# Gate matrices of a recurrent group: three rounded products in place of an fp32 product

## The chip, the cores and the metric

The kernel runs on one core of a Trainium2 chip. The metric is device time in microseconds of one execution of the whole program; lower is better. TensorE (PE) multiplies matrices into eight PSUM banks, ScalarE (ACT) and VectorE (DVE) work on rows of up to 128 partitions, GpSimd (POOL) does some elementwise work, and SyncE (SP) issues most of the transfers. Each engine runs its own queue in order; semaphores tie the queues together.

## The reference, cut to what matters

One layer of a hybrid decoder. All input columns come from one projection; three head groups read them; one output projection mixes the groups. The change touches group A, the recurrent one, whose 1024 channels are eight tiles of 128:

```
rg_u, rg_buf_new = _causal_conv(rg_x, rg_buf, rg_conv_w, rg_conv_b)     # width 4
ub = u.reshape(bsz, seqlen, RG_BLOCKS, RG_BLOCK_W)                      # 8 blocks of 128
r = sigmoid(einsum('blki,kij->blkj', ub, w_a) + b_a)
i = sigmoid(einsum('blki,kij->blkj', ub, w_i) + b_i)
log_a = -RG_C * r * softplus(-lam)
a = exp(log_a)
bterm = sqrt(-expm1(2.0 * log_a)) * (i * u)
h = scan(h -> a * h + bterm);   rg_out = h * silu(rg_gate)
```

Inputs are fp32: a prompt of 1024 tokens and 8 samples of 4 tokens, 1056 columns in all; with the convolution's history between the samples a row is 1080 wide.

## The kernel before, in words

The kernel passes through phases with a barrier after each: R (the recurrent group), O0 (its share of the output projection), then the state-space group, attention and their projections. At the end of phase R every engine that takes part drains and waits for the others (`end_phase`), and SP waits too before it loads what O0 needs.

Large projections are not done in fp32. Both operands are split into a rounded part and a remainder (`hi`, `lo`, type F32R), and `split_product` issues three matmuls: hi by hi, hi by lo, lo by hi. ACT makes the rounded part with a copy; DVE or POOL makes the remainder with a subtraction.

Phase R goes through the eight channel tiles, i = 0 to 7. For each tile:

- PE projects the x columns of the tile (unit 2i) and then its gate columns (unit 2i+1), each as three thirds of 352 columns; a third is eight `split_product` calls, so a unit is 72 matmuls. They lie in banks 0 to 5.
- ACT waits for `gate_mixed` of the tile before, since `r_xpad` is also scratch for it, then copies the three x thirds into `r_xpad` (`evac_padded`, L971 to L974), splits a streamed weight unit (`hi_units`, L958), and takes the tanh of the gate thirds (`gate_thirds`, L981).
- DVE convolves `r_xpad` into `r_u` in four steps of 1080 columns (`convolve`, L1270 and L1273), signals `rg_conv`, and multiplies the gate thirds (`gate_thirds`, L1294).
- PE multiplies `r_u` by the two 128x128 gate matrices in `r_w`, in fp32, in three thirds of 360 columns: six products, L681. The two matrices write bank 6 and bank 7. Each product signals `rg_gates`; a product of the next third into the same bank waits for the tanh that reads it (`rg_tanh`).
- ACT takes those tanhs into `r_th` and `r_v` (L1077), one for each product, each waiting for its own product; then exp, tanh, square (L1083 to L1087) and, after DVE's L1423, a square root (L1089).
- DVE finishes: three elementwise steps, the scan (L1432), and the product with the gate into `mix` (L1436, L1437), which signals `gate_mixed`.

PE goes straight on to the projections of tile i+1 once it has issued the gate products of tile i. SP waits for `rg_gates` of tile i-2 before it loads the gate matrices of tile i and the next two streamed units.

Of the kernel before, what the change touches and what calls it, by code (L numbers as in the profile page):

```python
# [23 lines left out]
F32 = mybir.dt.float32  # L24
F32R = mybir.dt.float32r
ALU = mybir.AluOpType
ACT = mybir.ActivationFunctionType
AX = mybir.AxisListType

P = 128  # L30
# [7 lines left out]
K1 = 3  # L38
PADW = K1 + SEQ + NB * (K1 + DS)
CV = PADW - K1  # L40
# [28 lines left out]
J_RG = 0  # L69
# [44 lines left out]
def hybrid_step(nc, A, O):  # L114
    with ExitStack() as top:
        def sem(name):
            return top.enter_context(nc.semaphore(name))

        def sb(stack, name, shape, dt=F32):
            return stack.enter_context(nc.sbuf_tensor(name, shape, dt))  # L120
# [10 lines left out]
        bank = top.enter_context(nc.psum_tensor("bank", [P, 8, 512], F32))  # L131
# [19 lines left out]
        with ExitStack() as c:  # L151
            d_w = sb(c, "d_w", [P, NT * NH])
            d_wh = sb(c, "d_wh", [P, NT * NH], F32R)
            d_wl = sb(c, "d_wl", [P, NT * NH], F32R)
            r_par = sb(c, "r_par", [P, NT, 8])
            r_der = sb(c, "r_der", [P, 3, NT])
            r_tmp = sb(c, "r_tmp", [P, 4, NT])
            r_state = sb(c, "r_state", [P, NT, NB * K1])
            r_h0 = sb(c, "r_h0", [P, NT, NB])
            r_w = sb(c, "r_w", [P, 2, 2 * P])  # L160
            r_xpad = sb(c, "r_xpad", [P, PADW + 1])
            r_u = sb(c, "r_u", [P, PADW + 1])
            r_th = sb(c, "r_th", [P, PADW + 1])
            r_v = sb(c, "r_v", [P, PADW + 1])
            r_a = sb(c, "r_a", [P, PADW + 1])
            r_t = sb(c, "r_t", [P, PADW + 1])
            r_g = sb(c, "r_g", [P, T])
            r_edge = sb(c, "r_edge", [P, NT, 27])
            r_last = sb(c, "r_last", [P, NT, 9])
# [100 lines left out]
        rpar_in, rpar_ready = sem("rpar_in"), sem("rpar_ready")  # L270
        rw_in = [sem("rw_in0"), sem("rw_in1")]
        rg_conv = sem("rg_conv")
        rg_gates, rg_tanh = sem("rg_gates"), sem("rg_tanh")
        rg_decay = sem("rg_decay")
        rg_s, rg_root = sem("rg_s"), sem("rg_root")
# [126 lines left out]
        def _(sp):  # L402
# [19 lines left out]
            load_units(2, RAW)  # L422
            for i in range(NT):
                if i >= 2:
                    sp.wait_ge(rg_gates, 6 * (i - 1))
                sp.dma_start(r_w[:, i % 2, :], A["w_rg"][i].rearrange("p a c -> p (a c)")).then_inc(rw_in[i % 2], 16)
                load_units(2 * i + RAW, 2 * i + 2 + RAW)
            load_units(2 * NT + RAW, U_ORG + AHEAD)
# [135 lines left out]
        def _(pe):  # L564
            mm = nc.tensor.matmul
# [98 lines left out]
            for i in range(NT):  # L664
                def x_bank_free(c):
                    if i:
                        pe.wait_ge(proj_evac, 3 * (i - 1) + c + 1)

                def g_bank_free(c):
                    if i:  # L670
                        pe.wait_ge(gate_used, 3 * (i - 1) + c + 1)
                project_unit(J_RG + 2 * i, U_RG + 2 * i, x_bank_free)
                project_unit(J_RG + 2 * i + 1, U_RG + 2 * i + 1, g_bank_free)
                pe.wait_ge(rg_conv, i + 1)
                pe.wait_ge(rw_in[i % 2], 16 * (i // 2 + 1))
                for c in range(3):
                    cols = slice(K1 + c * (CV // 3), K1 + (c + 1) * (CV // 3))
                    for w in range(2):
                        if 3 * i + c:
                            pe.wait_ge(rg_tanh, 2 * (3 * i + c) - 1 + w)  # L680
                        mm(bank[:, 6 + w, 0:CV // 3], r_w[:, i % 2, w * P:(w + 1) * P], r_u[:, cols],  # L681
                           start=True, stop=True).then_inc(rg_gates, 1)

            pe.wait_ge(d_lo, 1)
            pe.wait_ge(proj_evac, 3 * NT)
# [140 lines left out]
            for k in range(NT):  # L826
# [8 lines left out]
                for i in range(2):  # L835
                    n = U_Z + 3 * k + 1 + i
# [110 lines left out]
        def _(act):  # L947
            own = Steps(act, act_step)
            fn = nc.scalar.activation
# [24 lines left out]
                    fn(padded_samples(dst)[:, :, K1:], src[:, LP:CW].rearrange("p (b i) -> p b i", i=DS),  # L974
                       ACT.Copy).then_inc(proj_evac, 1)

            def gate_thirds(j, dst):

                for c in range(3):
                    act.wait_ge(proj_ready, 3 * j + c + 1)  # L980
                    fn(dst[:, CW * c:CW * c + CW], bank[:, 3 * (j % 2) + c, 0:CW], ACT.Tanh, scale=0.5).then_inc(gate_tanh, 1)  # L981

# [83 lines left out]
            for i in range(NT):  # L1066
                if i:
                    act.wait_ge(gate_mixed, i)
                for c in range(3):
                    evac_padded(J_RG + 2 * i, c, r_xpad)  # L1070
                hi_units(2 * i + 5)
                gate_thirds(J_RG + 2 * i + 1, r_g)
                for c in range(3):
                    cols = slice(K1 + c * (CV // 3), K1 + (c + 1) * (CV // 3))
                    for w, dst in ((0, r_th), (1, r_v)):
                        act.wait_ge(rg_gates, 6 * i + 2 * c + w + 1)
                        fn(dst[:, cols], bank[:, 6 + w, 0:CV // 3], ACT.Tanh, scale=0.5,  # L1077
                           bias=r_der[:, 1 + w, i:i + 1]).then_inc(rg_tanh, 1)
                hi_units(2 * i + 6)
                act.wait_ge(rg_tanh, 6 * i + 6)  # L1080
                cols = slice(K1, K1 + CV)
                cp = r_der[:, 0, i:i + 1]
                own.did(fn(r_a[:, cols], r_th[:, cols], ACT.Exp, scale=cp, bias=cp))  # L1083
                fn(r_t[:, cols], r_th[:, cols], ACT.Tanh, scale=cp, bias=cp).then_inc(rg_decay, 1)
                own.settle()
                act.wait_ge(rg_conv, i + 1)
                fn(r_xpad[:, cols], r_a[:, cols], ACT.Square).then_inc(rg_decay, 1)  # L1087
                act.wait_ge(rg_s, i + 1)
                fn(r_xpad[:, cols], r_t[:, cols], ACT.Sqrt, scale=-0.25).then_inc(rg_root, 1)  # L1089
# [32 lines left out]
            for k in range(XBC):  # L1122
# [5 lines left out]
                for i, cols in enumerate(conv_parts(k)):  # L1128
# [3 lines left out]
                    cols = slice(K1 + cols.start, K1 + cols.stop)  # L1132
# [112 lines left out]
        def _(dve):  # L1245
# [37 lines left out]
            def fill_history(dst, state):  # L1283
                own.did(copy(padded_samples(dst)[:, :, 0:K1], state.rearrange("p (b j) -> p b j", j=K1)))

            def gate_thirds(j, n, buf, kept=None):

                for c in range(3):
                    dve.wait_ge(gate_tanh, 3 * n + c + 1)
                    cols = slice(CW * c, CW * c + CW)  # L1290
                    if c == 2 and kept is not None:
                        own.did(stt(kept, buf[:, SEQ:T], 1.0, bank[:, 3 * (j % 2) + c, LP:CW], ALU.add, ALU.mult))
                        cols = slice(CW * c, SEQ)
                    stt(buf[:, cols], buf[:, cols], 1.0, bank[:, 3 * (j % 2) + c, 0:cols.stop - cols.start], ALU.add,  # L1294
                        ALU.mult).then_inc(gate_used, 1)
                dve.wait_ge(gate_used, 3 * n + 3)
# [109 lines left out]
            z, e, w, lw = (r_tmp[:, i, :] for i in range(4))  # L1406
# [4 lines left out]
            for i in range(NT):  # L1411
                fill_history(r_xpad, r_state[:, i, :])
                own.settle()
                dve.wait_ge(proj_evac, 3 * i + 3)
                edges(r_edge[:, i, :], r_xpad)
                convolve(r_xpad, r_u, lambda k: r_par[:, i, k:k + 1], r_par[:, i, 4:5], rg_conv)
                gate_thirds(J_RG + 2 * i + 1, i, r_g)
                dve.wait_ge(rg_conv, i + 1)
                dve.wait_ge(rg_tanh, 6 * i + 6)
                cols = slice(K1, K1 + CV)  # L1420
                own.did(stt(r_v[:, cols], r_v[:, cols], 1.0, r_u[:, cols], ALU.add, ALU.mult))
                dve.wait_ge(rg_decay, 2 * i + 2)
                stt(r_t[:, cols], r_xpad[:, cols], 1.0, r_t[:, cols], ALU.add, ALU.mult).then_inc(rg_s, 1)  # L1423
                dve.wait_ge(rg_root, i + 1)
                own.settle()
                own.did(tt_(r_v[:, cols], r_v[:, cols], r_xpad[:, cols], ALU.mult))

                own.did(nc.vector.memset(padded_samples(r_a)[:, :, K1 - 1:K1], 0.0))
                own.settle()
                own.did(copy(padded_samples(r_v)[:, :, K1 - 1:K1], r_h0[:, i, :].unsqueeze(2)))  # L1430
                own.settle()
                own.did(nc.vector.tensor_tensor_scan(r_th[:, cols], r_a[:, cols], r_v[:, cols], 0.0, ALU.mult, ALU.add))  # L1432
                own.settle()
                copy(r_last[:, i, 0:1], r_th[:, K1 + SEQ - 1:K1 + SEQ])
                copy(r_last[:, i, 1:9].unsqueeze(2), padded_samples(r_th)[:, :, K1 + DS - 1:K1 + DS])
                stt(mix[:, i, 0:SEQ], r_th[:, K1:K1 + SEQ], 0.5, r_g[:, 0:SEQ], ALU.mult, ALU.mult)  # L1436
                stt(sample(mix[:, i, :]), padded_samples(r_th)[:, :, K1:], 0.5, sample(r_g), ALU.mult,  # L1437
                    ALU.mult).then_inc(gate_mixed, 1)
# [329 lines left out]
```

## Time and profile before

| | |
|---|---|
| three runs, median (lowest, highest) | 1356.53 us (1354.88, 1357.49) |
| span of the profiled execution | 1357.3 us |
| PE busy, share of the span | 1285.6 us, 95% |
| DVE, ACT, POOL busy | 661.6, 408.3, 339.9 us |
| L681 (fp32 gate products) | 96 matmul records, 36.9 us busy |

The profiled execution has no separate time beside its span; the span lies 0.8 us above the median of the runs. An fp32 product of one bank appears as two weight loads (PEld) and two matmuls (PE). A matmul's duration in the records includes the time its last column needs to leave the array, so back-to-back matmuls overlap; what one costs in a stream is the distance between starts. PEclk is the granted TensorE clock, 1.00 for 2.4 GHz and 0.50 for 1.2 GHz.

### The profile page before, as it was taken

The numbers are of one execution on the slowest core, as the hardware profiler recorded it, in microseconds if no ns is written. First come the engines' busy times: TensorE is split into PE (matmuls) and PEld (weight loads), VectorE is DVE, ScalarE is ACT, GpSimd is POOL, SyncE is SP. The second block draws the span as 40 slices with busy tenths as digits, with TensorE's granted clock in tenths as the row PEclk, the third lists the DMA queues.
The fourth block names the chain that finished last, engine by engine and source line by source line (L and its number), as shares of the span: only waits on it lengthen the run. The fifth ranks groups of instructions, "written<-read, shape, count | busy, mean of one in ns | idle before, by whom it ended". The sixth has DMA issues, their size and how long they took to land.

```text
span 1357.3 us, 17368 instructions
## 1 busy us (share of the span) xinstructions
PE 1285.6 (95%) x7337; PEld 1128.9 (83%) x7337; DVE 661.6 (49%) x870; ACT 408.3 (30%) x625; POOL 339.9 (25%) x180
## 2 busy tenths in 40 slices
PE   7999999798999979999999989999999999999994
PEld 7789998576899977777799978789997779998773
DVE  6656665565377784777533343641003331213388
ACT  6465546432222222111143332212212221112220
POOL 2121212011222223333266550203220001112057
PEclk9899999898999995888899998999999999998997
DMA  7111110324211110111242234424102221234233
GB/s 258 35 47 59 36 51 1 123 89 132 89 48 47 47 33 35 60 50 47 77 141 94 93 116 138 136 83 153 43 10 93 94 78 47 98 136 160 67 130 136
DMA packets 37373, 115.77 MB, mean 85 GB/s; under 512 B 5152, under 2 KB 7088, under 8 KB 34736
## 3 DMA queue, kind: packets, MB, share of 16 engines
q1 hardware_dynamic: 22752, 83.34, 17.8%
q10 hardware_dynamic: 14544, 31.33, 7.1%
q8 instruction: 58, 0.95, 0.3%
q14 instruction: 19, 0.16, 0.0%
HBM read 92.38 MB, written 22.27 MB: 84 GB/s over the span
## 4 chain that ended last, share of the span: by engine, by line
PE 85%; DVE 6%; ACT 3%; POOL 2%; issue 1%; SPq 1%; DMA 1%; DVEq 0%; ACTq 0%
PE bank L568 21%; PE bank L569 20%; PE bank L570 20%; PE bank L878 2%; PE bank L901 2%; PE bank L681 2%; PE bank L891 2%; PE bank L783 2%; PE bank L917 2%; PE bank L777 2%; PE bank L748 2%; PE bank L790 1%; PE bank L752 1%; DVE c_y L1273 1%; PE bank L731 1%
## 5 line engine op out<-in xcount | busy, mean ns | idle before, releaser
L496 POOL TENSOR_TENSOR wlo<-wraw,whi 128x1024 fp32r<-128x1024 f32 x87 | 223.8, 2578 | 886.2 <-ACT whi L958 885.6
L568 PE MATMUL bank<-xh,whi 128*128 128x352 f32 x1248 | 410.5, 329 | 11.6 <-DVE wlo L1300 8.3
L570 PE MATMUL bank<-xh,wlo 128*128 128x352 f32 x1248 | 400.9, 321 | 0.0
L569 PE MATMUL bank<-xl,whi 128*128 128x352 f32 x1248 | 400.8, 321 | 0.0
L568 PEld LDWEIGHTS bank<-xh,whi 128*128 128x128 f32 x1248 | 235.0, 188 | 14.5 <-DVE wlo L1300 8.3
L569 PEld LDWEIGHTS bank<-xl,whi 128*128 128x128 f32 x1248 | 235.5, 189 | 0.9
L570 PEld LDWEIGHTS bank<-xh,wlo 128*128 128x128 f32 x1248 | 234.5, 188 | 0.0
L568 PE MATMUL bank<-whi,o_mh 128*128 128x512 f32 x384 | 157.1, 409 | 21.2 <-DVE o_ml L1316 10.3
L569 PE MATMUL bank<-wlo,o_mh 128*128 128x512 f32 x384 | 155.4, 405 | 0.0
L570 PE MATMUL bank<-whi,o_ml 128*128 128x512 f32 x384 | 155.0, 404 | 0.0
L958 ACT ACTIVATE whi<-wraw 128x1024 fp32r<-128x1024 f32 x92 | 96.1, 1056 | 75.8 <-DMA wraw<-in_w_stream 59.5
L568 PEld LDWEIGHTS bank<-whi,o_mh 128*128 128x128 f32 x384 | 75.1, 195 | 42.6 <-DVE o_ml L1319 11.5
L1030 ACT ACTIVATE o_mh<-mix 128x1024 fp32r<-128x1024 f32 (+2 forms) x54 | 52.5, 973 | 187.3 <-PE bank L570 171.9
L570 PEld LDWEIGHTS bank<-whi,o_ml 128*128 128x128 f32 x384 | 74.8, 195 | 17.6
L569 PEld LDWEIGHTS bank<-wlo,o_mh 128*128 128x128 f32 x384 | 74.9, 195 | 16.8
L1319 DVE TENSOR_TENSOR o_ml<-mix,o_mh 128x1024 fp32r<-128x1024 f32 (+1 forms) x48 | 68.0, 1418 | 19.5 <-ACT o_mh L1030 19.5
L1273 DVE SCALAR_TENSOR_TENSOR c_y<-c_xpad,c_par,c_y 128x1080 f32<-128x1080 f32 (+2 forms) x39 | 73.8, 1892 | 1.4
L1294 DVE SCALAR_TENSOR_TENSOR z_t<-z_t,bank 128x352 f32<-128x352 f32 x24 | 12.3, 520 | 80.0 <-ACT z_t L981 80.0
L1273 DVE SCALAR_TENSOR_TENSOR r_u<-r_xpad,r_par,r_u 128x1080 f32<-128x1080 f32 x24 | 48.9, 2036 | 0.8
L1294 DVE SCALAR_TENSOR_TENSOR a_row<-a_row,bank 128x352 f32<-128x352 f32 (+1 forms) x24 | 12.2, 507 | 64.5 <-ACT a_row L981 64.5
L1639 DVE COPY b_q<-mix 128x256 f32<-128x256 f32 x1 | 0.3, 294 | 86.5 <-ACT mix L964 86.5
L681 PE MATMUL bank<-r_u,r_w 128*128 128x360 f32 x96 | 36.9, 510 | 5.0 <-DVE r_u L1273 4.3
(250 smaller groups left out, 1712.7 us busy)
## 6 DMA issues: line engine op xcount, KB each, us to landing
wraw<-in_w_stream SPq DMA_DIRECT2D x92, 512.0 KB, 3.7
partial<-o_part ACTq DMA_DIRECT2D x40, 256.0 KB, 2.0
b_kv<-in_cache_k SPq DMA_DIRECT2D x8, 1024.0 KB, 4.8
b_kv<-in_cache_v SPq DMA_DIRECT2D x8, 1024.0 KB, 4.8
o_part<-partial ACTq DMA_DIRECT2D x24, 256.0 KB, 3.4
mix<-in_xT SPq DMA_DIRECT2D x8, 528.0 KB, 7.6
o_part<-in_x_tok ACTq DMA_DIRECT2D x16, 256.0 KB, 3.2
wraw<-in_h0T SPq DMA_DIRECT2D x8, 512.0 KB, 3.5
```

Of the source, the lines that this page charges most:

```text
L496: nc.gpsimd.tensor_tensor(wlo[:, n % SLOTS, :], wraw[:, n % RAW, :], whi[:, n % SLOTS, :].bitcast(F32), ALU.subtract).then_inc(lo_done, 1)
L568: mm(out, lh, rh, start=first, stop=False)
L569: mm(out, lh, rl, start=False, stop=False)
L570: return mm(out, ll, rh, start=False, stop=last)
L681: mm(bank[:, 6 + w, 0:CV // 3], r_w[:, i % 2, w * P:(w + 1) * P], r_u[:, cols], start=True, stop=True).then_inc(rg_gates, 1)
L748: mm(bank[0:q, 2 + b, h * q:(h + 1) * q], s_sel[:, h0 + h, 0:1].to_broadcast([48, q]), s_acs[:, tk], start=(h == 0), stop=False, skip_grou ...
L777: mm(bank[:, 4, t * Q:(t + 1) * Q], k_h[:, (4 * g + t) * P:(4 * g + t + 1) * P], bc[:, 2 + g, tt * P:tt * P + Q], start=True, stop=True)
L783: last = mm(bank[r:r + HD, 5, (h // 2) * q:(h // 2 + 1) * q], k_xs[0:q, g, h, :], decayed[:, h, :], start=True, stop=True)
L958: fn(whi[:, n % SLOTS, :], wraw[:, n % RAW, :], ACT.Copy).then_inc(hi_done, 1)
L1030: fn(mh[:, n % 2, first:, 0:m], mix[:, first:, n % NTT * P:n % NTT * P + m], ACT.Copy).then_inc(mix_hi, 1)
L1273: last = stt(o, src[:, part.start + k:part.stop + k], w(k), o, ALU.mult, ALU.add)
L1319: tt_(o_ml[s][:, n % 2, first:, :] if m == P else mh[:, n % 2, :, ST:2 * ST], mix[:, first:, n % NTT * P:n % NTT * P + m], mh[:, n % 2, fi ...
```

## The change

The gate products of L681 become three F32R products each. What that adds and moves:

- New buffers: `r_wh`, `r_wl` for the split gate matrices (two slots), and `r_uh`, `r_ul` for the split convolved input. `r_uh` and `r_ul` share their memory with `r_v` and `r_th`.
- ACT copies `r_w` to `r_wh` (256 columns) after `hi_units(2 * i + 5)`, and copies `r_u` to `r_uh` (1080 columns) between its second and third gate tanh, after `rg_conv`.
- DVE subtracts to make `r_wl` right after the convolution, then does the first two gate thirds, then makes `r_ul` in three thirds of 360 columns, then the last gate third.
- PE waits for `u_lo` of each third and issues `split_product` for each of the two matrices.
- ACT's gate tanhs wait for both products of a third, no longer for one each, because they write over the memory that the products read.
- SP's wait before it reloads `r_w` is now for `rw_lo`.

```diff
             r_w = sb(c, "r_w", [P, 2, 2 * P])
+            r_wh = sb(c, "r_wh", [P, 2, 2 * P], F32R)
+            r_wl = sb(c, "r_wl", [P, 2, 2 * P], F32R)
             r_xpad = sb(c, "r_xpad", [P, PADW + 1])
             r_u = sb(c, "r_u", [P, PADW + 1])
+            with ExitStack() as halves:
+                r_uh = sb(halves, "r_uh", [P, PADW + 1], F32R)
+                r_ul = sb(halves, "r_ul", [P, PADW + 1], F32R)
+            r_v = sb(c, "r_v", [P, PADW + 1])
             r_th = sb(c, "r_th", [P, PADW + 1])
-            r_v = sb(c, "r_v", [P, PADW + 1])
...
                 if i >= 2:
-                    sp.wait_ge(rg_gates, 6 * (i - 1))
+                    sp.wait_ge(rw_lo, i - 1)
...
-                pe.wait_ge(rg_conv, i + 1)
-                pe.wait_ge(rw_in[i % 2], 16 * (i // 2 + 1))
                 for c in range(3):
                     cols = slice(K1 + c * (CV // 3), K1 + (c + 1) * (CV // 3))
+                    pe.wait_ge(u_lo, 3 * i + c + 1)
                     for w in range(2):
                         if 3 * i + c:
                             pe.wait_ge(rg_tanh, 2 * (3 * i + c) - 1 + w)
-                        mm(bank[:, 6 + w, 0:CV // 3], r_w[:, i % 2, w * P:(w + 1) * P], r_u[:, cols],
-                           start=True, stop=True).then_inc(rg_gates, 1)
+                        wc = slice(w * P, (w + 1) * P)
+                        split_product(bank[:, 6 + w, 0:CV // 3], r_wh[:, i % 2, wc], r_wl[:, i % 2, wc],
+                                      r_uh[:, cols], r_ul[:, cols], True, True).then_inc(rg_gates, 1)
...
-                gate_thirds(J_RG + 2 * i + 1, r_g)
+                if i >= 2:
+                    act.wait_ge(rg_gates, 6 * (i - 1))
+                act.wait_ge(rw_in[i % 2], 16 * (i // 2 + 1))
+                fn(r_wh[:, i % 2, :], r_w[:, i % 2, :], ACT.Copy).then_inc(rw_hi, 1)
+
+                def gate_input_hi():
+                    act.wait_ge(rg_conv, i + 1)
+                    fn(r_uh[:, K1:K1 + CV], r_u[:, K1:K1 + CV], ACT.Copy).then_inc(u_hi, 1)
+                gate_thirds(J_RG + 2 * i + 1, r_g, gate_input_hi)
...
-                        act.wait_ge(rg_gates, 6 * i + 2 * c + w + 1)
+                        act.wait_ge(rg_gates, 6 * i + 2 * c + 2)
...
-                gate_thirds(J_RG + 2 * i + 1, i, r_g)
+                dve.wait_ge(rw_hi, i + 1)
+                tt_(r_wl[:, i % 2, :], r_w[:, i % 2, :], r_wh[:, i % 2, :].bitcast(F32), ALU.subtract).then_inc(rw_lo, 1)
+
+                def gate_input_lo():
+                    dve.wait_ge(u_hi, i + 1)
+                    dve.wait_ge(rg_conv, i + 1)
+                    for c in range(3):
+                        cols = slice(K1 + c * (CV // 3), K1 + (c + 1) * (CV // 3))
+                        tt_(r_ul[:, cols], r_u[:, cols], r_uh[:, cols].bitcast(F32), ALU.subtract).then_inc(u_lo, 1)
+                gate_thirds(J_RG + 2 * i + 1, i, r_g, before_last=gate_input_lo)
```

`gate_thirds` on ACT and DVE gets an argument `before_last`, called before the third with c == 2.

## Rows read from the trace of the kernel before

**Rows 1.** The page, part 4: shares of the chain that ended last.

```profile
PE 85%; DVE 6%; ACT 3%; POOL 2%; issue 1%; SPq 1%; DMA 1%; DVEq 0%; ACTq 0%
```

**Rows 2.** Tile 1's gates, then projections: us, busy PE PEld DVE ACT POOL, PEclk, DMA.

```profile
66.39:70.51 4.12, 4.03 (x15) 1.92 (x14) 0.52 (x1) 2.81 (x6) 0.00 (x0) 1.00 0.00 0
70.51:93.55 23.04, 23.04 (x146) 22.93 (x145) 15.98 (x19) 12.10 (x16) 5.06 (x2) 1.00 0.16 53
```

**Rows 3.** Timeline, PEld, tile 1: start us, us, instruction [idle before].

```profile
66.39 0.96 PEld L681 LDWEIGHTS bank<-r_u,r_w 128*128 128x128 f32 x4
67.97 0.30 PEld L681 LDWEIGHTS bank<-r_u,r_w 128*128 128x128 f32 x2 [0.62 <-ACT r_th L1077]
...
70.09 0.30 PEld L681 LDWEIGHTS bank<-r_u,r_w 128*128 128x128 f32 x2 [0.31 <-ACT r_v L1077]
...
70.81 0.19 PEld L569 LDWEIGHTS bank<-xl,whi 128*128 128x128 f32 x1
...
93.55 0.96 PEld L681 LDWEIGHTS bank<-r_u,r_w 128*128 128x128 f32 x4
```

**Rows 4.** Timeline, ACT, tile 1 and the start of tile 2.

```profile
66.75 0.46 ACT L981 ACTIVATE r_g<-bank 128x352 f32<-128x352 f32 x1 [3.35 <-PE bank L570]
67.35 0.56 ACT L1077 ACTIVATE r_th<-bank,r_der 128x360 f32<-128x360 f32 x1
67.96 0.56 ACT L1077 ACTIVATE r_v<-bank,r_der 128x360 f32<-128x360 f32 x1
68.88 0.56 ACT L1077 ACTIVATE r_th<-bank,r_der 128x360 f32<-128x360 f32 x1 [0.36 <-PE bank L681]
...
71.01 0.56 ACT L1077 ACTIVATE r_v<-bank,r_der 128x360 f32<-128x360 f32 x1
...
83.85 0.82 ACT L971 ACTIVATE r_xpad<-bank 128x352 f32<-128x352 f32 x2 [5.53 <-DVE mix L1437]
```

**Rows 5.** Timeline, DVE and POOL, tile 1 and the convolution's end in tile 2.

```profile
65.16 0.95 DVE L1294 SCALAR_TENSOR_TENSOR r_g<-r_g,bank 128x352 f32<-128x352 f32 x2
...
72.59 2.66 POOL L496 TENSOR_TENSOR wlo<-wraw,whi 128x1024 fp32r<-128x1024 f32 x1 [11.25 <-ACT whi L958]
...
92.33 0.94 DVE L1294 SCALAR_TENSOR_TENSOR r_g<-r_g,bank 128x352 f32<-128x352 f32 x2
```

**Rows 6.** Groups by line and shape, 0 to 260 us: busy, mean ns.

```profile
L1087 ACT ACTIVATE r_xpad<-r_a 128x1080 f32<-128x1080 f32 x8 | 8.7, 1093 | 0.0
L1319 DVE TENSOR_TENSOR o_ml<-mix,o_mh 128x768 fp32r<-128x768 f32 x1 | 1.0, 957 | 0.2 <-ACT o_mh L1030 0.2
L1316 DVE TENSOR_TENSOR o_ml<-mix,o_mh 128x256 fp32r<-128x256 f32 x1 | 0.4, 427 | 1.0 <-ACT o_mh L1029 1.0
```

**Rows 7.** Timelines, tile 0: PEld, then ACT's first and last gate tanh.

```profile
37.20 0.50 PEld L681 LDWEIGHTS bank<-r_u,r_w 128*128 128x128 f32 x2 [4.62 <-DVE r_u L1273]
...
38.81 0.56 ACT L1077 ACTIVATE r_th<-bank,r_der 128x360 f32<-128x360 f32 x1 [5.43 <-PE bank L681]
...
43.85 0.56 ACT L1077 ACTIVATE r_v<-bank,r_der 128x360 f32<-128x360 f32 x1 [0.36 <-PE bank L681]
```

**Rows 8.** Stretches around tile 0's gates and around idle PE; columns as in rows 2.

```profile
37.20:41.90 4.70, 4.69 (x8) 2.49 (x9) 1.37 (x3) 1.68 (x3) 0.00 (x0) 0.50 0.00 0
245.60:248.30 2.70, 0.00 (x0) 0.00 (x0) 1.60 (x3) 1.01 (x2) 0.00 (x0) 1.00 0.20 43
254.10:256.80 2.70, 0.00 (x0) 0.00 (x0) 0.97 (x1) 2.58 (x3) 1.94 (x1) 1.00 0.93 348
257.30:260.30 3.00, 1.95 (x5) 1.56 (x6) 2.73 (x3) 0.51 (x3) 0.00 (x0) 0.50 0.60 193
```

**Rows 9.** The chain that ended last, after tile 7's last gate product.

```profile
235.38 1.28 ACT r_a L1083
...
249.70 4.00 DMA wraw<-in_w_stream
```

**Rows 10.** Waits of the transfer queue, 0 to 260 us: us, times, longest.

```profile
SPq L426 <- PE bank L681: 130.5, 6, 22.5
```

More of the change, by code:

```diff
@@ L272, in hybrid_step @@
         rg_conv = sem("rg_conv")
+        rw_hi, rw_lo, u_hi, u_lo = sem("rw_hi"), sem("rw_lo"), sem("u_hi"), sem("u_lo")
         rg_gates, rg_tanh = sem("rg_gates"), sem("rg_tanh")
@@ L975, in evac_padded, with gate_thirds @@
                        ACT.Copy).then_inc(proj_evac, 1)
-            def gate_thirds(j, dst):
+            def gate_thirds(j, dst, before_last=lambda: None):
                 for c in range(3):
+                    if c == 2:
+                        before_last()
                     act.wait_ge(proj_ready, 3 * j + c + 1)
@@ L1284, in fill_history, with gate_thirds @@
                 own.did(copy(padded_samples(dst)[:, :, 0:K1], state.rearrange("p (b j) -> p b j", j=K1)))
-            def gate_thirds(j, n, buf, kept=None):
+            def gate_thirds(j, n, buf, kept=None, before_last=lambda: None):
                 for c in range(3):
+                    if c == 2:
+                        before_last()
                     dve.wait_ge(gate_tanh, 3 * n + c + 1)
```

## The prediction

> **What bounds the kernel now.** I read the page first: the chain that ended last is 85% PE [rows 1], so work taken off PE should count. Then I looked at the phase the change lies in. In phase R one channel tile takes 27.16 us, from PE's first gate load at 66.39 to the next at 93.55 [rows 3]. Of it 23.04 us are projections at a granted clock of 1.00, 146 matmul records without a hole, so one every 0.158 us, and 4.12 us are the gate products [rows 2]. PE is therefore what sets the tile's period, but by how much must be read from the timelines of ACT and DVE, for they too form a loop through the tile: gate tanhs, exp to square root, scan, `mix`, copy into `r_xpad`, convolution, and back to the gate products. ACT's copy into `r_xpad` waits on DVE's `mix`, not on PE (the row at 83.85) [rows 4]. The convolution ends at 65.16, when DVE takes its next instruction [rows 5], and PE comes to the gates at 66.39. The loop's slack is 1.23 us a tile. Anything longer that is put into the loop lengthens every tile.
>
> **What is removed on PE.** An fp32 product of 360 columns costs 0.60 us: the last one's load starts at 70.09, and the projection's second load, which starts with its first matmul, at 70.81 [rows 3]; 0.12 to 0.13 of that 0.72 is the load before the first column moves. Three rounded products cost 3 x 0.158 x 360/352 = 0.485 us [rows 2]. Six a tile: 3.60 becomes 2.91, a gain of 0.69 us a tile if only PE counted. The Trainium skill ("FP8 and Floating Point Precision", TensorE Precision Notes) counts a true fp32 product as four passes; by that, three passes are 0.45 us and the gain 0.90 us a tile. The sum here uses 0.485.
>
> **Tanh after both products.** Before, ACT's tanh of matrix 0 runs while PE does matrix 1. Thirds follow each other at 68.88 - 67.35 = 1.53 us: 0.56 tanh, 0.06 to PE's load at 67.97, then 0.91 for load-in, product and drain [rows 3, 4]. Now the first tanh also waits for matrix 1, whose product may start only when the second tanh of the third before has freed bank 7. From the start of a third's first tanh: second tanh ends at 0.61 + 0.56 = 1.17; load 0.05 later; 0.13 load-in; 0.485 product; 0.16 drain (a 0.32 us record less its 0.158 spacing); 0.02 to ACT. That is 2.01 us, 0.48 more than now. From PE's first load (call it G): 0.13 + 6 x 0.162 + 0.16 + 0.02 = 1.28 to the first tanh, then 2 x 2.01, then 1.17 to the end of the last tanh: 6.47 us. Before it is 71.57 - 66.39 = 5.18 [rows 3, 4]. So the gate section becomes 1.29 us longer in the loop although PE's work in it shrinks. PE alone resumes projecting at about G + 5.1 instead of G + 4.3.
>
> The Trainium skill ("TensorE: Matmul & The Clock Gate", the architectural detail on the array) says that PE can pull weight loads ahead of running matmuls. If the waiting products' loads went early, a third would be some 0.13 us shorter twice, and seven tiles about 3.6 us. The trace speaks against it: the load itself sits idle 0.62 us until `r_th` is written (its row at 67.97) [rows 3].
>
> **Splitting the convolved input.** All of this lies between the convolution's end (call it C) and G, where now only 0.05 us need lie. On DVE: the weight remainder, 256 columns, 0.43 us [rows 6], of which 0.09 overlaps the next, so 0.34; two gate thirds, 0.86 (0.95 less overlap) [rows 5]; so DVE is ready for `r_ul` at C + 1.20. On ACT: idle then (its last gate tanh waits 3.35 us for PE [rows 4]), so the 1080-column copy starts at C + 0.13 and takes 1.09 [rows 6], C + 1.26 with the signal. Then the first third of `r_ul`: 360 columns between the rows of 256 (427 ns) and 768 (957 ns) [rows 6] give 0.535 us, and 0.06 to PE. G = C + 1.86. The other two thirds follow at 0.45 us each, before PE wants them. DVE waits for `u_hi` with the last gate third queued behind; that third is wanted only at `mix`. These prices hold with POOL idle, which it is: it had been idle 11.25 us before 72.59 [rows 5]. If the 1080-column copy cost as much as 1.28 or `r_ul` as little as 0.43 (the 256-column row), G - C would be 2.05 or 1.75.
>
> **The new period.** The rest of the loop, last tanh's end to the convolution's end, is 92.33 - 71.57 = 20.76 us [rows 4, 5], and nothing in it changes. ACT's weight copy (about 0.4 us) comes before gate tanhs that DVE reads only after the convolution. 6.47 + 20.76 + 1.86 = 29.09 us against 27.16: 1.93 us a tile. PE's own round would be 5.1 + 22.75 = 27.9, so PE, not the loop, now has slack: about 1.2 us idle in front of each gate section. Seven rounds: 13.5 us.
>
> **Tile 0.** PE has been waiting 4.62 us for the convolution, and its gate products run at 0.50 [rows 7, 8]. G moves from 37.20 to 39.0 by the same split. At half clock a matmul takes 0.30; six take 1.8, with load-in and drain 2.2 (the row of now: 38.81 - 37.20 = 1.61 with 1.2 of product, so 0.4). First tanh 41.2; a third every 0.57 + 0.05 + 2.2 = 2.82; last tanh ends at 41.2 + 5.64 + 1.17 = 48.0 against 44.41 [rows 7]: 3.6 us. I let the clock stay at half here, since PE has gaps where before it was busy without any (4.69 of 4.70 us [rows 8]); with a rise midway it would be some 2.5.
>
> **SP and the rest.** SP waits 130.5 us for `rg_gates` in six waits [rows 10]; `rw_lo` comes some 5 us earlier. Both the gate matrices and the streamed units are then loaded earlier, still a whole tile ahead of use: nothing gained or lost. Phase R ends through ACT, DVE and a transfer that SP may issue only after the barrier [rows 9], so the delay of tile 7's last tanh is passed on whole: no later slack takes it up.
>
> **The clock.** In the gate section PE will stream 2.9 us in 5.1, after 1.2 us idle. The rows do not settle whether 1.00 is kept. It was kept through 2.70 us of idleness at 245.60, and again idle at 254.10, but there it had fallen to 0.50 by 257.30 [rows 8]. If it falls in a tile, a third takes up to 2.82 instead of 2.01 and the first tanh comes up to 0.9 later: 0 to 2.5 us a tile, 0 to 17.5 in seven. I take 2 us in all, one or two tiles hit.
>
> **Sum** against the span: 1357.3 + 3.6 + 13.5 + 2.0 = 1376.4. The span lies 0.8 above the median of the runs, so 1375.6.
>
> **Rivals.**
> 1. *PE's work is all that counts* (faster). Eight tiles save 0.69 us: 5.5, so 1351. For it: 85% of the chain is PE, and PE has no hole in its projections. Against: it needs the splits and both tanhs hidden, that is under 1.23 us added to the loop, while the additions are 1.29 + 1.8. It decides from the point where the loop's additions, tanh order and split together, stay under 1.23. 3%. By the skill's four passes it would be 1349.
> 2. *Only one of the two additions shows.* If the first gate product need not wait for the split (or its wait is as short as 0.6 us), PE's round of about 27.9 to 28.4 us rules: 0.8 to 1.2 a tile, with tile 0 1363 to 1369. For it: PE arrives 1.23 us after C anyway. Against: the loop's sum. 10%.
> 3. *The clock falls in most tiles.* 1.5 to 2.5 us more in each: 1384 to 1392. For it: the new idle time is of the size of a third of the section. 15%.
> 4. *No difference*, the wait for both products hidden by the copies: 2%.
>
> My own case has 70%, and its own range is 1370 to 1381. The range 1366 to 1388 leaves out rival 1, most of rival 4 and the ends of 2 and 3. A time is told from no change at about 0.2%, 2.7 us. Faster 0.03, same 0.02, slower 0.95.
>
> **What would show it.** Tile period from first gate load to first gate load: 29.1 us. First gate load 1.86 us after the convolution. `r_th` tanhs 2.0 us apart. PE idle about 1.2 us before each gate section, released by `r_ul`; matmuls of L568 to L570 in bank 6 and 7 at 0.162. Tile 0's last tanh at 48. PEclk by tile in the gate section tells rival 3. I am wrong if the period is under 28.5, if PE has no idle time before the gates, or if the phases after R differ from before by more than a microsecond.

## The result: 1.3% slower

The changed kernel takes 1373.9 us (median of 4 runs, 1372.53 to 1374.28); the kernel before, beside it, 1356.23 (1354.88 to 1357.49). The ratio is 1.0127, 95% interval 1.0113 to 1.0142. The prediction was 1375.6, range 1366 to 1388. The profiled execution has a span of 1370.7 us; that of the kernel before had 1357.3.

The page, part 4, shows the change of bound in one line, to set beside [rows 1]:

```profile
PE 75%; DVE 13%; ACT 5%; issue 2%; POOL 2%; SPq 1%; DMA 1%; DVEq 0%; ACTq 0%
```

Ten points of the chain left PE; seven went to DVE and two to ACT. PE is still busy 94% of the span (95% before), so its busy share alone would have told nothing.

Next the stretches of tile 1's projections with the wait behind them and of tile 2's gates (us, busy PE, PEld, DVE, ACT, POOL, PEclk, DMA), which answer to [rows 2]. The last row is tile 7's gates:

```profile
75.40:99.20 23.80, 23.09 (x146) 22.80 (x144) 16.86 (x22) 13.89 (x19) 5.06 (x2) 1.00 0.08 27
99.20:104.20 5.00, 3.50 (x18) 2.97 (x19) 1.28 (x3) 2.02 (x4) 0.00 (x0) 1.00 0.33 113
243.20:248.20 5.00, 3.50 (x18) 2.91 (x19) 1.28 (x3) 2.02 (x4) 0.00 (x0) 1.00 0.00 0
```

The projections now leave 0.71 us of the stretch empty, and the gate section is 5 us with 3.5 busy, where it was 4.12 with 4.03. The granted clock is 1.00 in all seven gate sections of tiles 1 to 7.

The timeline of PE at tile 2's gates (start, us, instruction [idle before, releaser]) shows the two kinds of hole:

```profile
99.22 0.43 PE L574 MATMUL bank<-r_uh,r_wh 128*128 128x360 f32 x1 [0.73 <-DVE r_ul L1443]
99.49 0.32 PE L575 MATMUL bank<-r_ul,r_wh 128*128 128x360 f32 x1
99.65 0.33 PE L576 MATMUL bank<-r_uh,r_wl 128*128 128x360 f32 x1
99.81 0.32 PE L574 MATMUL bank<-r_uh,r_wh 128*128 128x360 f32 x1
...
101.21 0.40 PE L574 MATMUL bank<-r_uh,r_wh 128*128 128x360 f32 x1 [0.74 <-ACT r_th L1093]
...
103.16 0.40 PE L574 MATMUL bank<-r_uh,r_wh 128*128 128x360 f32 x1 [0.74 <-ACT r_th L1093]
```

0.73 us for the remainder of the convolved input, and twice 0.74 for a tanh. The matmuls start 0.16 apart, as forecast, except the first behind a hole, which comes with its weight load: the next one starts 0.23 to 0.27 us after it. ACT's timeline in the same place answers to [rows 4]:

```profile
100.50 0.56 ACT L1093 ACTIVATE r_th<-bank,r_der 128x360 f32<-128x360 f32 x1 [1.51 <-PE bank L576]
100.96 0.55 ACT L1093 ACTIVATE r_v<-bank,r_der 128x360 f32<-128x360 f32 x1
102.45 0.56 ACT L1093 ACTIVATE r_th<-bank,r_der 128x360 f32<-128x360 f32 x1 [0.94 <-PE bank L576]
102.91 0.55 ACT L1093 ACTIVATE r_v<-bank,r_der 128x360 f32<-128x360 f32 x1
104.41 0.56 ACT L1093 ACTIVATE r_th<-bank,r_der 128x360 f32<-128x360 f32 x1 [0.94 <-PE bank L576]
104.87 0.55 ACT L1093 ACTIVATE r_v<-bank,r_der 128x360 f32<-128x360 f32 x1
...
129.30 0.56 ACT L1093 ACTIVATE r_th<-bank,r_der 128x360 f32<-128x360 f32 x1 [1.51 <-PE bank L576]
```

A third comes every 1.95 us instead of 1.53. And DVE's timeline between the convolution and the gates, against [rows 5]:

```profile
97.37 0.42 DVE L1436 TENSOR_TENSOR r_wl<-r_w,r_wh 128x256 fp32r<-128x256 f32 x1
97.71 0.95 DVE L1312 SCALAR_TENSOR_TENSOR r_g<-r_g,bank 128x352 f32<-128x352 f32 x2
98.63 1.42 DVE L1443 TENSOR_TENSOR r_ul<-r_u,r_uh 128x360 fp32r<-128x360 f32 x3
```

From the convolution's end at 97.37 to PE's first gate matmul at 99.22 pass 1.85 us.

The tile's period, between first gate tanhs of neighbouring tiles (129.30 - 100.50), is 28.80 us; it was 27.16.

Tile 0, ACT's timeline, answers to [rows 7]:

```profile
41.04 0.56 ACT L1093 ACTIVATE r_th<-bank,r_der 128x360 f32<-128x360 f32 x1 [2.53 <-PE bank L576]
...
43.92 0.56 ACT L1093 ACTIVATE r_th<-bank,r_der 128x360 f32<-128x360 f32 x1 [1.87 <-PE bank L576]
...
47.26 0.55 ACT L1093 ACTIVATE r_v<-bank,r_der 128x360 f32<-128x360 f32 x1
```

The last tanh begins at 47.26, against 43.85. Tile 7's last tanh, before (L1077) and after (L1093):

```profile
233.97 0.56 ACT L1077 ACTIVATE r_v<-bank,r_der 128x360 f32<-128x360 f32 x1
248.87 0.55 ACT L1093 ACTIVATE r_v<-bank,r_der 128x360 f32<-128x360 f32 x1
```

It begins 14.9 us later. The first copy of phase O0, which waits for the end of phase R, is later by the same (262.19 against 247.29). So the whole delay is there at the end of phase R. The phases behind it are the same program in both kernels; what they do to the time is taken up at the sum below.

### The profile page after: what moved, and what is told of

Same layout as the page of the kernel before. It is cut to its first block, busy times and chain, and to the rows that moved or that the text cites. A ratio compares the mean times of both kernels' runs of the same rounds, so it can differ in the third digit from the quotient of the medians.

```text
span 1370.7 us, 17541 instructions
## 1 busy us (share of the span) xinstructions
PE 1283.8 (94%) x7385; PEld 1138.2 (83%) x7385; DVE 675.1 (49%) x902; ACT 416.9 (30%) x641; POOL 339.9 (25%) x180
## 4 chain that ended last, share of the span: by engine, by line
PE 75%; DVE 13%; ACT 5%; issue 2%; POOL 2%; SPq 1%; DMA 1%; DVEq 0%; ACTq 0%
PE bank L574 19%; PE bank L575 18%; PE bank L576 18%; DVE r_u L1289 3%; PE bank L884 2%; PE bank L907 2%; PE bank L897 2%; PE bank L789 2%; PE bank L923 2%; PE bank L754 2%; PE bank L783 2%; PE bank L796 1%; DVE r_th L1459 1%; PE bank L758 1%; DVE c_y L1289 1%
## 5 line engine op out<-in xcount | busy, mean ns | idle before, releaser
L574 PE MATMUL bank<-xh,whi 128*128 128x352 f32 x1248 | 408.9, 328 | 11.5 <-DVE wlo L1318 8.2
L575 PE MATMUL bank<-xl,whi 128*128 128x352 f32 x1248 | 401.1, 321 | 0.0
L574 PEld LDWEIGHTS bank<-xh,whi 128*128 128x128 f32 x1248 | 235.3, 189 | 13.6 <-DVE wlo L1318 8.2
L575 PEld LDWEIGHTS bank<-xl,whi 128*128 128x128 f32 x1248 | 235.8, 189 | 0.1
L574 PE MATMUL bank<-whi,o_mh 128*128 128x512 f32 x384 | 157.7, 411 | 19.5 <-DVE o_ml L1334 10.7
L575 PE MATMUL bank<-wlo,o_mh 128*128 128x512 f32 x384 | 155.5, 405 | 0.0
L574 PEld LDWEIGHTS bank<-whi,o_mh 128*128 128x128 f32 x384 | 75.0, 195 | 41.0 <-issue 11.9
L575 PEld LDWEIGHTS bank<-wlo,o_mh 128*128 128x128 f32 x384 | 75.3, 196 | 17.1
L1149 ACT ACTIVATE c_t<-c_y 128x1080 f32<-128x1080 f32 (+2 forms) x13 | 13.5, 1037 | 89.4 <-DVE mix L1536 61.6
```

The costliest lines, as they stand in the source:

```text
L574: mm(out, lh, rh, start=first, stop=False)
L575: mm(out, lh, rl, start=False, stop=False)
```

## The experiments

For each run the table gives the tile's period and how much later than in the kernel before tile 7's last gate tanh begins (from the traces), and the ratio to runs of the kernel before that were made beside it.

| run | period, us | tile 7's last tanh, us | ratio (95% interval) |
|---|---|---|---|
| before | 27.16 | 0 | 1 |
| changed kernel | 28.80 | +14.9 | 1.0127 (1.0113 to 1.0142) |
| e1: a tanh for each product | 27.38 | +1.9 | 1.0015 (1.0002 to 1.0027) |
| e2: split first, in thirds | 28.27 | +11.6 | 1.0072 (1.0051 to 1.0094) |
| e3: both | 26.85 | -2.5 | 0.9984 (0.9974 to 0.9994) |
| e4: before, tanhs wait for both | 28.54 | +13.0 | 1.0107 (1.0092 to 1.0122) |
| e5: before, split alone | 27.86 | +5.7 | 1.0051 (1.0031 to 1.0070) |
| e6: changed, fp32 products | 29.51 | +21.9 | 1.0171 (1.0150 to 1.0193) |
| e7: changed, SP's old wait | 28.80 | +15.4 | 1.0120 (1.0101 to 1.0139) |
| e8: both, and more banks | 25.87 | -8.9 | 0.9940 (0.9928 to 0.9952) |
| e9: before, and more banks | 26.53 | -4.5 | 0.9970 (0.9958 to 0.9981) |

The theory: two costs lie in series on the loop through ACT and DVE, the tanhs that wait for both products and the split of the convolved input; PE's shorter products cannot pay for them. The rivals: only one of the two counts, or only PE's work does.

**e1, each tanh waits for its own product.** The halves share memory with `r_a` and `r_t`, which are written only after all six products:

```diff
+            r_v = sb(c, "r_v", [P, PADW + 1])
+            r_th = sb(c, "r_th", [P, PADW + 1])
             with ExitStack() as halves:
                 r_uh = sb(halves, "r_uh", [P, PADW + 1], F32R)
                 r_ul = sb(halves, "r_ul", [P, PADW + 1], F32R)
-            r_v = sb(c, "r_v", [P, PADW + 1])
-            r_th = sb(c, "r_th", [P, PADW + 1])
...
-                        act.wait_ge(rg_gates, 6 * i + 2 * c + 2)
+                        act.wait_ge(rg_gates, 6 * i + 2 * c + w + 1)
```

> The changed kernel, but r_uh and r_ul share memory with r_a and r_t instead of r_v and r_th, and each gate tanh waits for its own product again. Theory (the wait for both products and the split of the convolved input both lie on the loop through ACT and DVE): in the changed kernel a third's first tanh comes 1.95 us after the last one's; one product of three rounded matmuls (0.49 us) leaves that interval, so 1.46 us. The first tanh comes 0.49 earlier. Gate section in the loop 1.3 us shorter, period 27.5 us against 28.8, tile 0 (half clock) 2.2 us shorter: 11 us faster than the changed kernel, some 6 us slower than the kernel before. Rival, only the split of the input costs: nothing changes, 1373. Rival, only this wait costs: back to the time before, 1356, or a little under.

Measured: 1359.5 us against 1357.5 of the kernel before. The period is 27.38 us (27.5 expected); thirds follow at 1.46 us as expected. Tile 0's last tanh comes 3.1 us earlier than in the changed kernel (44.19 against 47.26), where 2.2 were expected: the granted clock went from 0.51 (42 to 43 us) to 1.00 (43 to 44 us) in its last third, as it had in the kernel before. The time is two us above the kernel before, where 6 were expected. The rival that only the split costs is out. The other (only this wait costs) expected the time of before or a little under; it was a little over, and the next run tells it apart.

**e2, the split first and in thirds.**

```diff
-                    fn(r_uh[:, K1:K1 + CV], r_u[:, K1:K1 + CV], ACT.Copy).then_inc(u_hi, 1)
+                    for c in range(3):
+                        cols = slice(K1 + c * (CV // 3), K1 + (c + 1) * (CV // 3))
+                        fn(r_uh[:, cols], r_u[:, cols], ACT.Copy).then_inc(u_hi, 1)
...
-                    dve.wait_ge(u_hi, i + 1)
                     dve.wait_ge(rg_conv, i + 1)
                     for c in range(3):
+                        dve.wait_ge(u_hi, 3 * i + c + 1)
...
-                gate_thirds(J_RG + 2 * i + 1, i, r_g, before_last=gate_input_lo)
+                gate_input_lo()
+                gate_thirds(J_RG + 2 * i + 1, i, r_g)
```

> The changed kernel, but ACT copies the convolved input in three thirds, and DVE makes the three remainders right after the weight remainder, before it multiplies any gate third. Theory: the first gate load comes 1.15 us after the convolution's end instead of 1.8, so 0.65 us less in the loop; PE's idle time before the gates (0.7 us) shrinks to nearly nothing; period 28.15 us; with tile 0 about 5 us faster than the changed kernel, 1369. Rival, only the wait for both products costs: PE just waits less, the time stays at 1373 to 1374.

Measured: 1368.5 us, period 28.27 (28.15 expected). PE's and DVE's timelines in tile 2, to compare with the ones above:

```profile
97.20 0.41 DVE L1438 TENSOR_TENSOR r_wl<-r_w,r_wh 128x256 fp32r<-128x256 f32 x1
97.92 1.42 DVE L1445 TENSOR_TENSOR r_ul<-r_u,r_uh 128x360 fp32r<-128x360 f32 x3 [0.31 <-ACT r_uh L1089]
98.51 0.43 PE L574 MATMUL bank<-r_uh,r_wh 128*128 128x360 f32 x1 [0.20 <-DVE r_ul L1445]
```

From the convolution's end to the first gate matmul now pass 1.31 us instead of 1.85 (1.15 were expected), and the period is 0.53 shorter. The rival in which PE just waits less is out: the 0.5 us came off the period, tile for tile.

**e3, both.**

> Both edits at once. Theory: the loop is 26.85 us, shorter than PE's own round of 22.75 us of projections and 4.2 us of gate section, so PE sets the period again, at 27.0 us, 0.15 less than before the change; tile 0 still loses some 0.5 us to the split. 15 us faster than the changed kernel, within 2 us of the kernel before: 1355 to 1357. If the two costs did not add (a single one bounding), this would equal the better of the two single edits, 1363.

Measured: 1355.8 us against 1357.5, ratio 0.9984, period 26.85. The two gains add (1.42 and 0.53 make 1.95, and the period fell by 1.95), and PE has no wait for `r_ul` left: tile 2's last projection matmul starts at 92.94 and the first gate matmul at 93.10. The loop is just as long, for the gate load at 93.01 comes 1.31 us behind the convolution's end at 91.70, as in e2; both bound the period here. This is the first kernel in which the rounded products show a gain over the kernel before, 0.31 us a tile.

**e4, the wait for both products alone**, in the kernel before with its fp32 products:

```diff
-                        act.wait_ge(rg_gates, 6 * i + 2 * c + w + 1)
+                        act.wait_ge(rg_gates, 6 * i + 2 * c + 2)
```

> The kernel before with one edit: each gate tanh waits for both fp32 products of its third. Theory: a third's first tanh follows the last one's after 2.1 us instead of 1.53; PE resumes projecting 1.15 us later in each tile, and PE is the bound here (the loop, 27.6 us, stays under PE's round of 28.3): about 8 us in seven tiles and 3 in tile 0 at half clock, 1367. Rival, the wait hides behind PE's products as the tanhs do now: 1356.

Measured: 1371.7 us, period 28.54. That is 1.38 us a tile, not 1.15, so 1367 was too low. 1.21 of it lie in the gate section (from its first load to the next projection's, 103.28 - 97.95 = 5.33 us against 97.67 - 93.55 = 4.12) and 0.17 in the projections, which have no hole; why those take longer is open. The mechanism is the one expected: PE is the bound, since the convolution of the next tile ends at 125.55 and PE comes to the gates at 126.49. The weight loads (PEld) of tile 2 show the hole that one wait opens:

```profile
97.95 0.96 PEld L681 LDWEIGHTS bank<-r_u,r_w 128*128 128x128 f32 x4
100.13 0.30 PEld L681 LDWEIGHTS bank<-r_u,r_w 128*128 128x128 f32 x2 [1.23 <-ACT r_th L1077]
...
102.26 0.30 PEld L681 LDWEIGHTS bank<-r_u,r_w 128*128 128x128 f32 x2 [1.23 <-ACT r_th L1077]
```

1.23 us before a load instead of 0.62 [rows 3], and thirds 2.13 us apart. In tile 0 the two stretches of this kernel read

```profile
38.00:42.00 4.00, 3.35 (x6) 1.49 (x6) 0.31 (x1) 1.01 (x2) 0.00 (x0) 0.50 0.00 0
42.00:46.00 4.00, 3.35 (x7) 1.49 (x6) 0.00 (x0) 1.01 (x2) 0.00 (x0) 0.50 0.00 0
```

where in the kernel before 38 to 42 is busy 4.00 at 0.50, and 42 to 46 has 0.99. In this kernel, with PE idle between the thirds, the clock is still at 0.50 when the third pair of products runs, and the last tanh of tile 0 comes 3.2 us later.

**e5, the split alone**, with fp32 products and a tanh for each (e1's memory and waits, SP's old wait); the products read the unsplit input, so the halves are made and not used:

```diff
-                        split_product(bank[:, 6 + w, 0:CV // 3], r_wh[:, i % 2, wc], r_wl[:, i % 2, wc],
-                                      r_uh[:, cols], r_ul[:, cols], True, True).then_inc(rg_gates, 1)
+                        mm(bank[:, 6 + w, 0:CV // 3], r_w[:, i % 2, wc], r_u[:, cols],
+                           start=True, stop=True).then_inc(rg_gates, 1)
```

> The fp32 products and a tanh wait for each product, as before the change, but all halves are made and PE waits for the remainder of each third (the products read the unsplit r_u and r_w, so the halves are made and not used). This prices the split alone. Theory: first gate load 1.8 us after the convolution instead of 1.23, the loop 27.75 us, PE waits about 0.6 us in each tile; tile 0 plus the rest 5 to 6 us slower than before, 1362. Rival, the additions hide behind PE: 1356 to 1357.

Measured: 1364.1 us, ratio 1.0051, period 27.86 (27.75 expected), PE waiting 0.58 us for `r_ul` in a tile. The split is not hidden behind PE.

**e6, fp32 products in the changed kernel.** The same edit of the products, made in the changed kernel (tanhs wait for both; SP's old wait).

> The changed kernel with fp32 products in place of the three rounded ones; the halves are made and waited for, and the tanhs wait for both products, but the products read the unsplit r_u and r_w. This prices the products alone, under the changed kernel's waits. Theory: two products of a third take 1.2 us instead of 0.97, three thirds in a row, so the loop is 0.6 to 0.7 us longer; tile 0 at half clock 1.8: 6 us slower than the changed kernel, 1380. Rival, PE work counts only where PE is the bound and here it is idle before the gates, so its products do not matter: 1374.

Measured: 1381.1 us against 1356.9; period 29.51, 0.71 more than the changed kernel, thirds 2.19 us apart instead of 1.95. So the rounded products do save time even where PE waits elsewhere: a third's two products stand in the loop in full, because both tanhs wait for them. The rival that they no longer matter is out. The Trainium skill ("FP8 and Floating Point Precision", TensorE Precision Notes) counts four passes for a true fp32 product; here six products cost 0.66 us more as fp32 than as three rounded ones (e9 against e8, below), where four passes against three of 0.162 us would be 0.97, an estimate from that page's count. By rows, an fp32 product takes 0.60 us, which is 0.150 a pass if there are four, and rounded matmuls start 0.162 apart.

**e7, SP's old wait.**

```diff
-                    sp.wait_ge(rw_lo, i - 1)
+                    sp.wait_ge(rg_gates, 6 * (i - 1))
```

> The changed kernel with SP's old wait on the gate products before it loads the next gate matrices. Theory: no difference, 1373 to 1375. Rival, the earlier loads collide with something or help: more than 2 us either way.

Measured: 1372.9 us, ratio 1.0120, the same period to 0.02 us. SP's wait changes nothing that these runs show. Tile 7's last tanh comes 0.5 us later than in the changed kernel, but so does tile 1's (76.58 against 76.07): the half microsecond arises once, between the gates of tiles 0 and 1, where the granted clock came back later (0.51 from 49 to 50 us, against 1.00), and not in the period.

**e8, no waits in the gate section.** e3, and the middle third's products go to banks 1 and 2:

```diff
                     if i:
                         pe.wait_ge(proj_evac, 3 * (i - 1) + c + 1)
+                        if c:
+                            pe.wait_ge(rg_tanh, 6 * (i - 1) + 2 + c)
...
-                        if 3 * i + c:
-                            pe.wait_ge(rg_tanh, 2 * (3 * i + c) - 1 + w)
+                        if c == 0 and i:
+                            pe.wait_ge(rg_tanh, 6 * i - 1 + w)
+                        if c == 1:
+                            pe.wait_ge(proj_evac, 3 * i + 3)
+                        if c == 2:
+                            pe.wait_ge(rg_tanh, 6 * i + 1 + w)
-                        split_product(bank[:, 6 + w, 0:CV // 3], r_wh[:, i % 2, wc], r_wl[:, i % 2, wc],
+                        split_product(bank[:, (1 if c == 1 else 6) + w, 0:CV // 3], r_wh[:, i % 2, wc], r_wl[:, i % 2, wc],
...
-                        fn(dst[:, cols], bank[:, 6 + w, 0:CV // 3], ACT.Tanh, scale=0.5,
+                        fn(dst[:, cols], bank[:, (1 if c == 1 else 6) + w, 0:CV // 3], ACT.Tanh, scale=0.5,
```

> Both edits (a tanh wait for each product, the input's split first and in thirds), and the middle third's products go to banks 1 and 2, which the x columns have left, so that no product waits for a tanh of the third before; the next tile's x thirds wait for those tanhs instead. Theory (PE's rounded products are worth their 0.7 us a tile only once nothing in the gate section waits): gate section on PE 18 x 0.162 = 2.95 us, PE's round 25.7; loop: last tanh at 3.8 us after the first load, 20.75, split 1.2, together 25.75; period about 25.9 us against 27.16 before. Nine us faster than the kernel before: 1348. Rival, the loop does not shorten because ACT's six tanhs in a row bound it: 1355.

Measured: 1348.3 us against 1357.2, ratio 0.9940, period 25.87. It is the fastest kernel of the study. The stretches from tile 1's gates to tile 2's, and tile 2's gates themselves:

```profile
67.00:92.50 25.50, 25.50 (x162) 25.46 (x161) 17.80 (x24) 15.95 (x25) 5.05 (x2) 1.00 0.13 44
92.50:95.50 3.00, 3.00 (x21) 3.00 (x20) 2.08 (x5) 2.77 (x7) 0.00 (x0) 1.00 0.71 220
```

PE has no hole left, and the gate section is 3 us long. Its tanhs on ACT:

```profile
93.24 0.56 ACT L1102 ACTIVATE r_th<-bank,r_der 128x360 f32<-128x360 f32 x1
93.73 0.56 ACT L1102 ACTIVATE r_v<-bank,r_der 128x360 f32<-128x360 f32 x1
94.22 0.56 ACT L1102 ACTIVATE r_th<-bank,r_der 128x360 f32<-128x360 f32 x1
94.71 0.56 ACT L1102 ACTIVATE r_v<-bank,r_der 128x360 f32<-128x360 f32 x1
```

They follow PE's products at 0.49 us; ACT keeps up.

**e9, the same banks in the kernel before**, fp32 products and no split.

> The kernel before (fp32 products, no split) with the banks of the last edit alone. Theory: PE's gate section is 3.6 us without a hole, its round 26.35 against 27.16, and the loop (25.3) has slack: 6 us faster than the kernel before, 1350.5. Against the same edit with rounded products this prices the rounding where PE is nearly the bound: 0.5 us a tile.

Measured: 1353.3 us, ratio 0.9970, period 26.53 (26.35 expected). A gain of 6 us was expected, 4 came. With PE the bound in both, the rounded products take 26.53 - 25.87 = 0.66 us off a tile, although e8 also makes the halves, close to the 0.69 that the prediction worked out for PE's work alone.

## Why the prediction was right

**What bounds.** The slack of 1.23 us a tile in the loop behind PE was the number that decided. The additions to the loop came to 1.02 + 1.80 (forecast 1.29 + 1.8), of which the slack took 1.23 less the 0.05 that must lie there in any case; 1.64 a tile are left. In front of the gates PE's loads sat idle 1.02 us and its matmuls, whose records run on to the end of the drain, 0.73 (1.2 forecast, from load to load).

**Products.** Forecast 0.485 us for three rounded matmuls: the starts are 0.16 apart. Worth 0.69 us a tile on PE, measured as 0.66 (e9 against e8).

**Tanh after both products.** Right in kind, a little too dear. From the first load to the first tanh: 244.50 - 243.22 = 1.28 us in tile 7, the forecast number. But thirds follow at 1.95, not 2.01, and the last tanh ends 1.01 after its pair began, not 1.17. I had carried the 0.61 us between the two tanhs of a pair over from [rows 4]. That distance was not ACT's: it is the 0.60 us between the ends of two fp32 products. With both products done before the first tanh, the second starts 0.46 us after it, and in e8, where rounded products end 0.49 apart, 0.49 after it. e4 shows the same with fp32 products: there too, once both products are waited for, the second tanh starts 0.46 us after the first (99.52, 99.98). That is the one term of the loop that was mis-sized: 6.20 us instead of 6.47. The Trainium skill's rule that weight loads are pulled ahead of running matmuls (the architectural detail in "TensorE: Matmul & The Clock Gate") did not shorten the waits. Within a product the loads do run beside matmuls (L575's starts at 99.32, L574's matmul at 99.22). But in the changed kernel, too, the load of a product that waits for a tanh starts only after the tanh's end, at 72.26 in tile 1:

```profile
72.37 0.19 PEld L574 LDWEIGHTS bank<-r_uh,r_wh 128*128 128x128 f32 x1 [1.01 <-issue]
```

The 3.6 us that the prediction put on this for seven tiles do not follow from its own chain, in which only the two distances between thirds hold such a load: 2 x 0.13 us a tile are 1.8 us in seven.

**Split.** 1.86 us forecast from the convolution's end to the first gate load. In tile 7 it is 1.85 (the load at 243.22; the convolution ends at 97.37 + 5 x 28.80 = 241.37). A third of `r_ul` takes 527 ns (535 forecast), the copy 1107 (1093).

**Rest of the loop.** 20.75 us (126.17 - 105.42) against 20.76: unchanged, as said.

**Period.** 6.20 + 20.75 + 1.85 = 28.80 against 29.09 forecast. **Tile 0.** 3.4 us against 3.6.

**The clock.** I had put 2 us for tiles in which the clock falls; it fell in none. Rival 3 is out at these tiles, by the rows of all seven.

**The sum.** The last tanh of tile 7 is 14.9 us late in the traces: 3.4 and seven times 1.64. The forecast was 3.6 + 13.5 + 2.0 = 19.1, so it was 4.2 us too high where the mechanism can be measured: 2.0 for the clock, 2.0 for the period, 0.2 for tile 0. The medians differ by 17.7, between the two. That 1375.6 came within 1.7 us of 1373.9 is therefore in part luck: 2.8 us of the medians' difference are not explained by the mechanism, and they hide most of the error.

In e7, which has the same period, the two figures are nearer to each other (15.4 us in the trace, 16.1 between the medians), and the table's other runs lie within about 2.5 us of their trace column. The rest lies outside phase R, where the change touches nothing. From the first copy of O0 to the copy that opens the last output phase (1237.5 before, 1250.6 after) pass 990.2 us in the kernel before and 988.4 in the changed one, 1.8 less. Over the eleven profiled executions this stretch takes from 987.8 (e1) to 994.2 (e9). The unexplained 2.8 us are smaller than that scatter. Still, the lower end of the ratio's interval is 15.3 us, just above 14.9, and no run separates what makes these phases vary; it is left open.

**The signs of being wrong.** The period is above 28.5 and PE does sit idle before the gates, as the prediction asked. Its third sign, phases after R that differ by more than a microsecond, did come, by the 1.8 us above. It was set tighter than the same phases scatter from one execution to the next (6.4 us over the eleven), so it could not tell the theory from its rivals.

**Rivals.** Rival 1 (PE's work alone, 1351) fell by its own condition: the additions exceed 1.23. With the additions cut down (e3) the sign turns, but only 0.31 us a tile are gained, since the products still wait for tanhs; with those waits gone (e8 against e9) PE's work shows in full, 0.66. Rival 2 (only one addition shows) is refuted by e1 and e2: each alone leaves the other's cost, and together they add.

## What to carry to other kernels

Before cutting work on the busiest engine, measure the slack of the loop that runs beside it; here it was 1.23 us a tile under an engine 95% busy, and what the change added beyond it came back in full, 1.64 us in every tile. Where new buffers must share memory, look for a partner that is written after their last reader is done: the same two buffers placed over `r_a` and `r_t` instead of `r_v` and `r_th` were worth 13 us in the traces and 15 by the ratios. And shorter products paid more where nothing between them waited for a bank: 0.31 us a tile from the kernel before to e3, 0.66 from e9 to e8.

## What the runs showed of the hardware

- Two tanhs of 360 columns follow each other at 0.46 us when nothing is waited for in between, though each lasts 0.56 in the records.
- In the changed kernel the granted clock stayed at 1.00 in the gate sections of tiles 1 to 7, with PE busy 3.50 us (3.52 in tile 1) of 5.00 and idle 0.73 us before them. In tile 0 the clock was at 0.50 when the gates began: in the kernel before, where PE was busy 4.69 of the 4.70 us up to 41.9, it was 0.98 over 42 to 44 us; in e4 and in the changed kernel, where PE stood idle between the thirds, it was 0.50 to 46 and to 48 us.
- A weight load whose product waited for a tanh did not start before the tanh's end (72.37 after 72.26), though loads within a product ran beside matmuls.
- The stretch from the first copy of O0 to the last output phase, which no edit touches, took between 987.8 and 994.2 us in the eleven profiled executions.
